# Decode rows of the token-major projections in fp32 on four column groups, and one range clear of the semaphores

## The diff under test

Two things are changed. First, `token_major` no longer runs the fifth token tile in the split form. The 8 decode columns of `ht` (the activations in fp32) are copied once a layer into `dec_h`, 32 columns for each of the 8 channel tiles, of which the last 24 stay zero. Per block, after the first weight half, 8 plain fp32 matmuls multiply `dec_h` with the fp32 weights in the ring slot: channel tile k goes to rows 32 x (k mod 4) of one PSUM bank, so there are four partial sums in four groups of 32 rows. ScalarE copies the bank to `dec_sum`, one fp32 matmul with the constant `fold` adds up the four groups into 8 rows of another bank, and ScalarE copies those 8 rows to where the fifth tile stood. Five semaphores order this, and the load of a ring slot waits for these matmuls too. Second, `clear` gives GpSimd one instruction over the whole range of semaphore numbers in place of one for each semaphore.

```diff
--- before.py
+++ after.py
@@ -244,6 +244,8 @@
         small = sb("small", 512)[:, :]
         pages = sb("pages", DEC * NPG, I32, 1)[:, :]
         masks = sb("masks", 2560)[:, :]
+        dec_h = sb("dec_h", KD * 32)[:, :].rearrange("p (k n) -> p k n", k=KD)
+        dec_sum = sb("dec_sum", 512)[:, :]
         AR = 18688
         arena_at = aligned(nc.sbuf_base)
         arena = sb("arena", AR)[:, :]
@@ -303,7 +305,7 @@
 
 
         sems = {n: sem(n) for n in (
-            "split_high", "split_ready", "split_free", "y_split",
...
+            "split_high", "split_ready", "split_free", "dec_ready", "dec_made", "dec_copied", "dec_folded", "dec_stored", "y_split",
...
@@ -313,6 +315,8 @@
             "x_copied", "ba_made", "ba_masked", "br_made", "br_masked", "ka_made", "ka_masked", "kr_made", "kr_masked",
...
+        counted = range(min(s.num for s in sems.values()), max(s.num for s in sems.values()) + 1)
+        assert len(counted) == len(sems)
         chunk_scores, chunk_weighted, decode_added = sems["chunk_scores"], sems["chunk_weighted"], sems["decode_added"]
         x_copied, ba_made, ba_masked, br_made, br_masked = sems["x_copied"], sems["ba_made"], sems["ba_masked"], sems["br_made"], sems["br_masked"]
         ka_made, ka_masked, kr_made, kr_masked = sems["ka_made"], sems["ka_masked"], sems["kr_made"], sems["kr_masked"]
...
@@ -375,8 +381,7 @@
             with nc.Block() as block:
                 @block.gpsimd
                 def _(g):
-                    for s in sems.values():
-                        g.sem_clear(s)
+                    g.sem_clear(counted)
 
         def mm(out, lhsT, rhs, start=True, stop=True):
             return PE.matmul(out, lhsT, rhs, start=start, stop=stop, skip_group_check=True)
@@ -491,6 +496,7 @@
                 dv(V.memset(small, 0.0))
                 dv(V.memset(eps, EPS))
                 dv(V.memset(eps_ln, LNX_EPS))
+                dv(V.memset(dec_h, 0.0))
                 for h in h_raw:
                     dv(V.memset(h.bitcast(F32)[:, KD * T:], 0.0))
                 for k in range(KD):
@@ -735,6 +741,8 @@
                     if k:
                         v.wait_ge(act_for_dve, c["dve_from_act"].next())
                         V.tensor_tensor(hT[1][:, k - 1], ht[:, k - 1], hT[0][:, k - 1].bitcast(F32), sub).then_inc(h_ready, 1)
+                    if k == 4:
+                        V.tensor_copy(dec_h[:, :, 0:DEC], ht[:, :, SEQ:T]).then_inc(dec_ready, 1)
                 dv(V.tensor_tensor(lam, small[:, 6:7], small[:, 7:8], sub))
                 dv(V.tensor_tensor(lam, lam, li[:, bass.ds(l, 1), 0:1].rearrange("p a b -> p (a b)"), add))
                 dv(V.tensor_scalar(BR("subln"), BR("subln"), li[:, bass.ds(l, 1), 1:2].rearrange("p a b -> p (a b)"), None, mult))
@@ -803,7 +811,7 @@
 
             upper = ((4, 5), (6, 7))
 
-            def token_major(col0, n_blocks, n_split, gates=False, before=None):
+            def token_major(col0, n_blocks, n_split, first_block, gates=False, before=None):
 
 
                 with nc.Block() as block:
@@ -812,6 +820,7 @@
                         if before:
                             before[0](sp)
                         for b in range(2, n_blocks):
+                            sp.wait_ge(dec_made, first_block + b - 1)
                             load_w(sp, b % 2, w_in[:, col0 + 512 * b:col0 + 512 * (b + 1)])
                         if before:
                             sp.wait_ge(h_ready, KD)
@@ -832,20 +841,23 @@
                             return t
 
                         for n in range(2 * n_blocks):
-                            u = n % 2
+                            b, u = first_block + n // 2, n % 2
                             pe.wait_ge(split_ready, c["split_ready"].next())
                             if before and n == 0:
 
-                                pe.wait_ge(act_for_pe, c["pe_from_act"].next(5))
-                                for k in range(5):
+                                pe.wait_ge(act_for_pe, c["pe_from_act"].next(MT))
+                                for k in range(4):
                                     pe.wait_ge(h_ready, k + 1)
-                                    for m in range(4 if k < 4 else 0):
-                                        product(0, m, k)
-                                    if k:
-                                        t = product(0, 4, k - 1)
-                            for m in (() if before and n == 0 else range(5)):
+                                    for m in range(MT):
+                                        t = product(0, m, k)
+                            for m in (() if before and n == 0 else range(MT)):
                                 if u == 0:
                                     pe.wait_ge(act_for_pe, c["pe_from_act"].next())
+                                if u and m == 2:
+                                    pe.wait_ge(dec_copied, b + 1)
+                                    if b:
+                                        pe.wait_ge(dec_stored, b)
+                                    mm(pb[5][0:DEC, :], C("fold")[:, 0:DEC], dec_sum).then_inc(dec_folded, 1)
                                 for k in range(4):
                                     if before and n == 1 and m == 0:
                                         pe.wait_ge(h_ready, 5 + k)
@@ -854,11 +866,19 @@
                                     t.then_inc(pe_for_act, 1)
                             if u == 0:
                                 t.then_inc(split_free, 1)
-                        c["pe_from_act"].skip(5)
+                                pe.wait_ge(dec_ready, 1)
+                                if b:
+                                    pe.wait_ge(dec_copied, b)
+                                w = wslot(n // 2 % 2)
+                                for k in range(KD):
+                                    t = mm(pb[4][32 * (k % 4):32 * (k % 4) + 32, :], dec_h[:, k, :], w[:, k, :],
+                                           start=(k < 4), stop=(k >= 4))
+                                t.then_inc(dec_made, 1)
+                        c["pe_from_act"].skip(MT)
 
                     @block.scalar
                     def _(s):
-                        S.sem_inc(act_for_pe, 5)
+                        S.sem_inc(act_for_pe, MT)
                         if before:
                             before[2](s)
                         if n_split == 0:
@@ -869,14 +889,21 @@
                             s.wait_ge(split_free, c["split_free"].next())
                             if b + 1 < n_blocks:
                                 split_hi(s, w_split, 2 * b + 2, (b + 1) % 2, 0)
-                            for m in range(5):
-                                r = P if m < MT else DEC
+                            s.wait_ge(dec_made, first_block + b + 1)
+                            if first_block + b:
+                                s.wait_ge(dec_folded, first_block + b)
+                            S.activation(dec_sum, pb[4], ACT.Copy).then_inc(dec_copied, 1)
+                            for m in range(MT):
+                                if m == 2:
+                                    s.wait_ge(dec_folded, first_block + b + 1)
+                                    S.activation(arena[0:DEC, (b * 5 + MT) * 512:(b * 5 + MT + 1) * 512], pb[5][0:DEC, :],
+                                                 ACT.Copy).then_inc(dec_stored, 1)
                                 s.wait_ge(pe_for_act, c["act_from_pe"].next())
-                                c["act"](S.activation(arena[0:r, (b * 5 + m) * 512:(b * 5 + m + 1) * 512],
-                                                      pb[m][0:r, :], ACT.Copy))
+                                c["act"](S.activation(arena[:, (b * 5 + m) * 512:(b * 5 + m + 1) * 512], pb[m], ACT.Copy))
                                 S.sem_inc(act_for_pe, 1)
                             if b + 1 < n_blocks:
                                 split_hi(s, w_split, 2 * b + 3, (b + 1) % 2, 1, first=False)
+                        s.wait_ge(dec_stored, first_block + n_blocks)
                         if gates:
                             gate_hi(s, 0)
                             gate_hi(s, 1)
@@ -921,7 +948,7 @@
                 return pe_part, dve_part
 
 
-            token_major(RET0, 4, 1, gates=True, before=(start_sp, start_pe, start_s, start_v))
+            token_major(RET0, 4, 1, 0, gates=True, before=(start_sp, start_pe, start_s, start_v))
             Z = lambda b: at(arena, b * 2560, 5, 512)
             rot = [at(arena, 10240, 5, 512), at(arena, 12800, 5, 512)]
             qkT = at(arena, 0, 8, T)
@@ -1128,7 +1155,7 @@
                     pe_part(pe)
 
 
-            token_major(DIFF0, 3, 0)
+            token_major(DIFF0, 3, 0, 4)
             w_ada_rest = L("w_ada")[:, 4 * 512:12 * 512]
             NA = 6
             zq, zk, zv = Z(0), Z(1), Z(2)
```

(4 more changed lines are left out.)

## The program it belongs to

```python
mod = jnp.einsum('bd,de->be', jax.nn.silu(c), p['w_ada'][l]) + p['b_ada'][l]
sh1, sc1, gt1, sh2, sc2, gt2 = jnp.split(mod[:, None, :], 6, axis=-1)
h = rms_norm(x, p['norm1'][l]) * (1 + sc1) + sh1
z = jnp.einsum('bld,de->ble', h, p['w_in'][l])     # D = 1024 input channels
z_ret, z_diff, z_rwkv, z_gate = jnp.split(
    z, [RET_COLS, RET_COLS + DIFF_COLS, RET_COLS + DIFF_COLS + RWKV_COLS], axis=-1)
# RET_COLS = 2048: q, k, v and gate of the retention mixer
# DIFF_COLS = 1536: q, k and v of the differential attention
...
```

## Baseline

| | value |
|---|---|
| median of 3 runs | 3035.78 us (3029.86 to 3038.76) |
| the profiled execution, its own time | 3037.61 us |
| its span in the profile | 3035.8 us |
| mean granted TensorE clock | 0.901 of full speed |
| PE (matmuls) busy | 2651.2 us, 87% |
| DVE (VectorE) busy | 1449.3 us, 48% |
| ACT (ScalarE) busy | 819.8 us, 27% |
| POOL (GpSimd) busy | 168.3 us, 6% |

### One profiled run, no edit

How to read it: one execution, slowest core, us unless ns; L and a number is a source line. 1 busy time by engine, 2 the same in 40 slices (tenths; PEclk the granted TensorE clock), 3 DMA queues, 4 the chain that set the end, 5 groups by cost and what they waited for, 6 DMA issues and landing times. The chain is left out here.

```text
span 3035.8 us, 53932 instructions
## 1 busy us (share of the span) xinstructions
PE 2651.2 (87%) x23118; PEld 2343.6 (77%) x23118; DVE 1449.3 (48%) x2045; ACT 819.8 (27%) x1218; POOL 168.3 (6%) x102
## 2 busy tenths in 40 slices
PE   5988897988689898999969879888967989899997
PEld 2777774887477798999948768657945859899997
DVE  3334347343766765334351541654356666633343
ACT  1220224223211432333222111232242114323331
POOL 0021110310000000000000310213000000000000
PEclk9997998998588899999979979889975969999999
DMA  6312335631000342222341330557110015222232
GB/s 253 109 41 78 115 110 200 202 118 53 8 9 27 132 154 84 84 84 85 139 151 35 87 118 28 195 176 214 44 53 15 4 50 189 100 84 84 86 118 104
DMA packets 216312, 305.19 MB, mean 101 GB/s; under 512 B 28021, under 2 KB 97191, under 8 KB 214786
## 3 DMA queue, kind: packets, MB, share of 16 engines
q1 hardware_dynamic: 216066, 301.67, 29.6%
HBM read 266.49 MB, written 35.14 MB: 99 GB/s over the span
## 5 line engine op out<-in xcount | busy, mean ns | idle before, releaser
L382 PE MATMUL pb<-h_high,f_high 128*128 128x260 f32 x1984 | 401.5, 284 | 4.9 <-DVEq L2680 4.9
L382 PE MATMUL pb<-h_low,f_high 128*128 128x260 f32 x1984 | 398.6, 282 | 0.0
L382 PE MATMUL pb<-h_high,f_low 128*128 128x260 f32 x1920 | 387.6, 283 | 0.0
L557 DVE TENSOR_TENSOR w_low<-ring,w_high 128x2048 fp32r<-128x2048 f32 x66 | 151.3, 2293 | 404.3 <-ACT w_high L549 402.9
L382 PEld LDWEIGHTS pb<-h_high,f_high 128*128 128x128 f32 x1984 | 306.5, 188 | 5.3 <-issue 5.3
L382 PEld LDWEIGHTS pb<-h_low,f_high 128*128 128x128 f32 x1984 | 307.6, 189 | 0.0
L557 DVE TENSOR_TENSOR f_low<-ring,f_high 128x2048 fp32r<-128x2048 f32 x60 | 137.6, 2293 | 338.8 <-ACT h_high L551 214.1
L382 PEld LDWEIGHTS pb<-h_high,f_low 128*128 128x128 f32 x1920 | 294.5, 188 | 0.0
L760 POOL TENSOR_TENSOR g_low<-yT,g_high 128x512 fp32r<-128x512 f32 x96 | 166.1, 1736 | 1946.6 <-ACT g_high L756 1946.6
L382 PE MATMUL pb<-w_high,h_high 128*128 128x512 f32 x560 | 225.1, 402 | 21.3 <-DVEq L561 11.8
L382 PE MATMUL pb<-w_high,h_low 128*128 128x512 f32 x560 | 224.1, 400 | 0.0
(11 more groups left out here) (368 smaller groups left out, 4534.8 us busy)
## 6 DMA issues: line engine op xcount, KB each, us to landing
ring<-in_w_ff_dram SPq DMA_DIRECT2D x32, 2048.0 KB, 7.8
ring<-in_w_in_dram SPq DMA_DIRECT2D x20, 2048.0 KB, 9.0
ring<-in_w_ada_dram SPq DMA_DIRECT2D x18, 2048.0 KB, 8.2
yT<-in_w_in_dram SPq DMA_DIRECT2D x96, 256.0 KB, 3.6
arena<-in_w_ada_dram SPq DMA_DIRECT2D x9, 2048.0 KB
gate_spill_dram<-yT SPq DMA_DIRECT2D x48, 260.0 KB, 4.0
arena<-gate_spill_dram SPq DMA_DIRECT2D x12, 1040.0 KB, 5.5
arena<-in_cache_k_diff_dram SPq DMA_DIRECT2D x32, 256.0 KB, 3.0
```

What stands on the lines that cost most here:

```text
L382: return PE.matmul(out, lhsT, rhs, start=start, stop=stop, skip_group_check=True)
L557: t = V.tensor_tensor(ws[n % 2][1], ring[slot][:, u * 2048:(u + 1) * 2048], ws[n % 2][0].bitcast(F32), sub)
```

## On the chip

New time over old: 0.9847, so faster.

With the change the kernel takes a median of 2989.87 us (4 runs, 2985.86 to 2991.61), against 3036.88 us (4 runs) before. The ratio is 0.9847, with a 95% interval of 0.9829 to 0.9866: 47 us, or 1.5%, faster. A second set on another occasion gave 2990.08 us against 3033.16 us, ratio 0.9858 (0.9835 to 0.9880). The forecast was 2975 us, so some 15 us of the gain that was reckoned with did not show.

What follows compares the result with a forecast made beforehand. TensorE was taken to bound the token-major stages, at granted clock 1.00. From 3035.8 us, 38 us for 14 blocks and 22 us for three clears were subtracted, giving 2975.8 us; predicted 2975 us, range 2958 to 2996.

Steps and rivals of the forecast that it cites:

- The removed matmuls: Token-major stages, per block: dropping the fifth token tile's 24 matmuls, 0.233 us apart, saves 5.6 us of TensorE.
- The column groups: Token-major blocks: eight 32-column fp32 matmuls take 1.92 us at full clock; 7.4 us if the four groups did not overlap.
- The net per block: Token-major stages: 5.6 us removed less 2.85 added saves 2.75 us a block, 38 us over 14 blocks.
- the fold: Token-major blocks: one fp32 matmul over 512 columns adds about 0.93 us of TensorE per block.
- The handshakes: Token-major blocks: ACT needs about 2.5 us before the fold, while TensorE has 5.6 us of token matmuls, so no delay.
- the later weight loads: Token-major blocks: weight loads start later but have over 20 us for about 9.
- The clear: Semaphore clears: of a 9.5 us gap 2 stay for barriers; one range instruction saves 7.5 us, 22 over three executions.
- The step that failed: Token-major stages: TensorE is busy without a break, so work taken from it shortens the span one for one.

Runs made afterwards that it cites:

- another variant: The changed kernel with its two new buffers placed behind the arena: median 2993.71 us (2975.36 to 2998.02), ratio 0.9840.

## Afterwards

### Why the prediction was right, and where its sum was off

The forecast was 2975 us, between 2958 and 2996; the kernel went from 3036.88 to 2989.87 us.

**The main cause of the measured outcome** is double, and the halves are too close to rank. TensorE's queue of back-to-back matmuls became shorter in the token-major stages (those that make the retention and attention slices, 512 columns a block), which TensorE alone bounds: a block went from 27.95 to 25.51 us, 34 us over 14 blocks. With this decode part alone, the semaphores still cleared one by one, the kernel took 3010.98 us, 25 us less than before. And the three stages that clear the semaphores became 23.3 us shorter; with the range clear alone the kernel took 3009.26 us, 27 us less.

**The removed matmuls**, 24 a block, were put at 5.6 us. That was right: the spacing of the others did not change.

**The column groups** were put at 1.92 us for the eight fp32 matmuls, by the same form elsewhere in the trace. They took 1.92 us. That they overlap is what makes the change pay: with all eight in one column group they took 7.05 us, and the kernel 3064.83 us, slower than before the change. The Trainium skill, "TensorE: Matmul & The Clock Gate", section "Part 3: Packing small matmuls — row/col tiling", gives 2.38 times for three column tiles of 32 columns over 512; these traces agree in kind and show 7.05 / 1.92 = 3.7 times for four tiles in fp32.

**The net per block** was put at 2.75 us (38 us in all) and measured 2.4 by the distance of two blocks (34 us). The eight matmuls take 2.06 us of TensorE's time and not 1.92, and the fold (the matmul that adds up the four partial sums) 1.16 and not 0.93, most of it because each step from split to fp32 matmuls and back costs about 0.1 us, four times a block. The term was too large by 4 us.

**The handshakes were taken to be off the path**, and that was right: TensorE is never idle in the blocks between 95 and 181 us, at a granted clock of 1.00, neither at the eight matmuls nor at the fold, and the later weight loads stop nothing.

**The clear** was put at 7.5 us each, 22 in all. VectorE's idle time at the three places fell by 8.0, 7.5 and 7.7 us, 23.3 in all. For 118 instructions that is about 65 ns each.

**The step that failed** was that work taken from TensorE in the token-major stages shortens the span one for one, in that the stages behind were taken to stay as they were; no term stood for them. The two retention stages, whose instructions are the same, went from 127.3 and 128.8 us to 135.4 and 136.2 us in one profiled execution, and to 132.0 and 134.1 us in a second: 10 to 15 us given back. The granted clock goes with it: in the stretch of the transposes it was 0.52 of full speed after and 1.00 before, and in the last part of the stage 0.84 against 1.00. In the first of those executions TensorE had been idle for 4.48 us ahead of the transposes, against 2.00 us before. In the second it had been idle for 2.38 us, and the 40 transposes took 8.78 us, against 5.96 before. When 14 matmuls with unused results were put there, the profiled execution had the clock at 1.00, 40 transposes in 5.96 us and stages of 127.2 and 130.3 us, at a span of 2977.0 us. Over 16 stages in eight profiled executions of all variants, the seven with 1.30 to 2.00 us of idle time had the transposes in 5.96 us, and the nine with 2.38 to 4.60 us in 7.40 to 10.02 us. With the range clear alone the stages stayed at 127.3 and 129.8 us, with the decode part alone they took 131.2 and 132.3 us, and with the new buffers moved behind the arena 135.6 and 133.8 us. So in these executions the loss belongs to the decode part, and neither the shorter clears nor the addresses make it.

**The sum once more**, from the spans 3035.8 and 2989.8 us: the blocks gave 4 us less than forecast, the clears 1 more, the retention stages took 15 back, and some 4 us were gained elsewhere that nothing here explains. Without these last 4 us, which are luck, the forecast would have been off by 18 us, only just inside its range.

What stays open is why the decode part brings it about. In the first execution the gate matmuls ended earlier in the stage, and one more of VectorE's rotation instructions met GpSimd at work; in the second the rotation was as before and the stages still took 132.0 and 134.1 us. With the decode part alone the first layer's idle time was 2.00 us, and the stage was 3.9 us longer all the same: a load of gate weights landed later, which made TensorE's last 20 transposes start 2.0 us later, and these ran at half clock. Why it landed later is open too. And filling the idle time did not lower the median (2989.74 us), while one of four executions of another variant came to 2975.36 us without any filling. So that this gap is the lever is not shown by the times. Other untouched stages vary as much from one execution to another: with the decode part alone the rest of layer 1 took 1127.6 us, against 1119.3 before.

### What to carry to other kernels

- When a few rows ride along in a full 128-row tile of a product that is split into three matmuls, they cost as much as a full tile: 5.6 us a block here. Plain fp32 with 32 columns in four column groups cost 3.2 us with the fold; in one group it cost 8.3, and the change lost. Price both before choosing.
- Clearing semaphores one by one in a stage of its own costs its full length every time: 118 of them took nearly 8 us, and one instruction over the range none that the trace shows.
- A stage with idle gaps on TensorE behind the one that gets shorter may change its clock, and the load that ends one of its waits may land at another time. Put a term for it in the sum (up to 8 us on a stage of 127 here), and compare stages by their own start and end, not only the whole time.

### What the runs showed of the hardware

- Each step between the split fp32r matmuls and the fp32 ones cost about 0.1 us: the last split matmul ahead of an fp32 group came 0.33 us ahead of it, and the first one behind it 0.34 us ahead of the next, against 0.23 elsewhere. Whether the type makes this, or the narrower shape (32 or 8 columns and not 128), no run separates.
- A TensorTensor of VectorE over 1280 elements took 1.49 us, and about 2.45 us where one of GpSimd's was already under way as it started. Timeline of POOL and DVE before:

```profile
209.08 2.63 POOL L760 TENSOR_TENSOR g_low<-yT,g_high 128x512 fp32r<-128x512 f32 x1 [7.08 <-ACT g_high L756]
210.62 2.44 DVE L954 TENSOR_TENSOR arena<-arena 128x1280 f32<-128x1280 f32 x1
```

  GpSimd's instruction had 1.1 us left when VectorE's started, and VectorE's took 0.95 us longer. The Trainium skill, "SBUF — State Buffer", section "SBUF: two separate sides", says that VectorE and GpSimd share a pair of ports, and that whichever starts first (VectorE with two inputs in SBUF, against a GpSimd instruction that reads SBUF) has it for its whole instruction, while the other waits. These rows agree.
- The same kernel took between 2985.5 and 2992.4 us in eight runs at mean granted clocks of 0.891 to 0.900; with 14 matmuls added it took from 2978.8 us (clock 0.904) to 2993.4 us. How the clock falls in the stages with gaps differs between executions of one and the same program.
